# Moving the bias residual subtractions to GpSimd, and two reorderings around the expert stage, in a float32 decoder layer

**Profile.** One profiled execution on the slowest core, in us unless ns is written; L12 is line 12 of the kernel. 1 busy time (PEld: TensorE's weight loads), 2 busy tenths in 40 slices (PEclk: granted clock), 3 DMA queues, 4 the chain that ended last, 5 costly groups with the idle time before them and its releaser, 6 DMA issues.

```text
span 1168.2 us, 11892 instructions
## 1 busy us (share of the span) xinstructions
PE 1095.1 (94%) x5049; PEld 508.6 (44%) x5049; DVE 298.3 (26%) x406; ACT 234.3 (20%) x302; POOL 15.2 (1%) x34
## 2 busy tenths in 40 slices
PE   6999999999999999989898989898989999999987
PEld 5987887633333333323232323232323232333335
DVE  4656676511111111112020202020202020202045
ACT  4564734201111010102010201020102010102033
POOL 1000000000000000000000000000000000000001
PEclk9999999999999999999999999999999999999999
DMA  9852457999999999999999999999999999999990
GB/s 303 293 217 108 178 218 296 418 422 428 433 430 430 433 432 430 431 430 430 434 432 432 431 431 433 431 431 432 434 432 431 431 431 431 426 429 425 427 399 36
DMA packets 27611, 449.18 MB, mean 385 GB/s; under 512 B 3103, under 2 KB 6843, under 8 KB 9948
## 3 DMA queue, kind: packets, MB, share of 16 engines
q1 hardware_dynamic: 26144, 444.89, 90.4%
q10 hardware_dynamic: 956, 2.36, 0.7%
q0 software_dynamic: 480, 1.47, 0.3%
HBM read 447.64 MB, written 1.07 MB: 384 GB/s over the span
## 4 chain that ended last, share of the span: by engine, by line
PE 70%; DMA 26%; ACT 1%; DVE 1%; issue 1%; SPq 0%; DVEq 0%; POOLq 0%; POOL 0%; ACTq 0%
PE ps L1490 40%; DMA ring<-in_w_moe 25%; PE ps L1163 6%; PE ps L1165 6%; PE ps L1164 6%; PE ps L1446 5%; PE ps L1568 2%; PE ps L1527 1%; PE ps L1454 1%; ACT stage L715 1%; DMA ring<-in_w_in 1%; PE ps L1246 1%; PE ps L1578 1%; PE ps L1497 1%; PE ps L1519 1%
## 5 line engine op out<-in xcount | busy, mean ns | idle before, releaser
L1490 PE MATMUL ps<-ring,xt 128*64 128x512 f32 x2048 | 452.3, 599 | 35.0 <-DMA ring<-in_w_moe 35.0
L1490 PEld LDWEIGHTS ps<-ring,xt 128*64 128x64 f32 x2048 | 145.0, 138 | 335.0 <-issue 281.3
L1490 PE MATMUL ps<-ring,stage 128*64 128x512 f32 x1024 | 227.0, 595 | 9.2 <-ACT stage L715 9.0
L1090 DVE TENSOR_SCALAR work<-ps 128x512 f32<-128x512 f32 x32 | 22.0, 687 | 443.2 <-PE ps L1490 443.2
L1490 PEld LDWEIGHTS ps<-ring,stage 128*64 128x64 f32 x1024 | 73.6, 137 | 140.1 <-issue 136.6
L710 ACT ACTIVATE work<-work 128x512 f32<-128x512 f32 x32 | 20.0, 626 | 516.9 <-DVE work L1090 516.9
L1104 DVE TENSOR_TENSOR h<-h,ps 128x1024 f32<-128x1024 f32 x30 | 36.6, 1221 | 258.7 <-PE ps L1568 258.2
L803 DVE TENSOR_TENSOR w_lo<-ring,w_hi 128x2048 fp32r<-128x2048 f32 (+1 forms) x29 | 65.3, 2253 | 40.1 <-ACT w_hi L532 40.0
L1163 PE MATMUL ps<-w_hi,x_hi 128*128 128x512 f32 (+1 forms) x160 | 62.1, 388 | 0.2 <-issue 0.2
L1164 PE MATMUL ps<-w_hi,x_lo 128*128 128x512 f32 (+1 forms) x160 | 60.7, 379 | 0.0
L1165 PE MATMUL ps<-w_lo,x_hi 128*128 128x512 f32 (+1 forms) x160 | 60.7, 379 | 0.0
(11 more groups left out here) (199 smaller groups left out, 814.2 us busy)
## 6 DMA issues: line engine op xcount, KB each, us to landing
ring<-in_w_moe SPq DMA_DIRECT2D x72, 4096.0 KB, 28.0
ring<-in_w_moe SPq DMA_DIRECT2D x47, 2048.0 KB, 20.6
ring<-in_w_in SPq DMA_DIRECT2D x10, 2048.0 KB, 8.3
ring<-in_w_out SPq DMA_DIRECT2D x2, 2048.0 KB, 7.2
ring<-in_w_ple_gate SPq DMA_DIRECT2D x4, 1024.0 KB, 29.5
ring<-in_w_in SPq DMA_DIRECT2D x3, 1024.0 KB, 10.0
ring<-in_w_gmlp_out SPq DMA_DIRECT2D x1, 2048.0 KB, 7.7
ring<-in_w_moe SPq DMA_DIRECT2D x2, 1024.0 KB, 30.7
```

The source lines that it names most:

```text
L1090: eng.tensor_scalar(glu[:, s, :], bank(s), LIMIT, None, ALU.min).then_inc(glu_ready, 1)
L1490: last = eng.matmul(o[r, :], x[:, r], w[:, e, cw, n0:n0 + BLKN], start=False, stop=stop, skip_group_check=True)
```

**Timings so far.**

| what | before |
|---|---|
| median of 3 runs | 1170.18 us (1170.01 to 1170.47) |
| the profiled execution | 1170.01 us, span 1168.2 us |
| TensorE busy | 1095.1 us (94%) |
| VectorE busy | 298.3 us (26%) |
| ScalarE busy | 234.3 us (20%) |
| GpSimd busy | 15.2 us (1%) |
| chain that ended last | PE 70%, DMA 26% |
| granted TensorE clock, mean | 0.993 |

**Task.**

```python
n = rmsnorm(h)
z = n @ W_in                      # q, k, v, u, v, two branch gates
h += (sigmoid(g_A) * A @ W_A + sigmoid(g_G) * G @ W_G) @ W_out
# per expert, for the tokens that chose it
gu = xe @ w_gate_up[e] + b_gate_up[e]
glu = minimum(gu[:, :1024], 7.0); lin = clip(gu[:, 1024:], -7.0, 7.0)
y = (glu * sigmoid(1.702 * glu) * (lin + 1.0)) @ w_down[e] + b_down[e]
h += sum(softmaxed_gate * y)
h += sigmoid(rmsnorm(h) @ W_pg) * (p @ W_pp)
out = rmsnorm(h)
```

**Modification.** The two residual subtractions of the bias move from VectorE to GpSimd, where they stand behind the loads of the layer norm's gains; both are now one operation of 3,072 columns, and so is ScalarE's first copy. `pick_for(0, 0)` moves from before the normalisation of the first half to behind the first selection of gates. In the last pair `gate_high(0)` stands before the copy of the second half of `ysb`, not behind it.

```diff
-BIAS_CUT = [slice(0, 3 * D // 2), slice(3 * D // 2, 3 * D)]
...
         pool.dma_start(lnb, a["ln_v_b"][0].partition_broadcast(P)).then_inc(ln_in, 16)
 
+        for k, rows in enumerate((slice(0, 2 * E), slice(0, E))):
+            pool.wait_ge(bias_part, k + 1)
+            pool.tensor_tensor(work[rows, :], work[rows, :], bias[rows, :], ALU.subtract).then_inc(bias_rest, 1)
...
             if k:
-                eng.wait_ge(bias_rest, k + 1)
+                eng.wait_ge(bias_rest, k)
             else:
                 eng.wait_ge(bias_in, 96)
             rows = slice(0, (3 - k) * E)
-            for part in (BIAS_CUT if k == 0 else [slice(0, 3 * D)]):
-                eng.activation(bias[rows, part], work[rows, part], ACT.Copy).then_inc(bias_part, 1)
+            eng.activation(bias[rows, :], work[rows, :], ACT.Copy).then_inc(bias_part, 1)
...
                 if u == 2:
-                    eng.wait_ge(bias_part, 4)
+                    eng.wait_ge(bias_part, 3)
...
             eng.activation(ysb[:, 0:BLKN], bank(4), ACT.Copy).then_inc(y_ready, 1)
+            if ends:
+                gate_high(0)
             eng.wait_ge(moe_free, pair * LOADS + (TURN + LOADS))
             eng.activation(ysb[:, BLKN:], bank(5), ACT.Copy).then_inc(y_ready, 1)
             if ends:
-                gate_high(0)
                 gate_high(1)
...
         for p in range(3, W_V):
             low(p)
-            if p == W_V - 2:
-                for k, part in enumerate(BIAS_CUT):
-                    rows = slice(0, 2 * E)
-                    eng.wait_ge(bias_part, k + 1)
-                    eng.tensor_tensor(work[rows, part], work[rows, part], bias[rows, part], ALU.subtract).then_inc(
-                        bias_rest, 1)
...
         low(W_V)
-        eng.wait_ge(bias_part, 3)
-        eng.tensor_tensor(work[0:E, :], work[0:E, :], bias[0:E, :], ALU.subtract).then_inc(bias_rest, 1)
...
         eng.wait_ge(small_in, 80)
-        pick_for(0, 0)
         eng.wait_ge(h_ready, 1)
...
         select_gates(0, 0)
+        pick_for(0, 0)
 
         eng.wait_ge(all_ranked, 1)
```

More of the change, by code:

```diff
@@ L971, in _ @@
         eng.wait_ge(gmoe_in, 16)
-        def pick_for(e, q):
-            eng.tensor_copy(picked[:, q, :].rearrange("p (e s) -> p e s", e=2),
-                            pick[:, bass.ds(e, 2)].unsqueeze(2).to_broadcast([3 * E, 2, CAP])).then_inc(pick_ready, 1)
         eng.wait_ge(small_in, 80)
-        pick_for(0, 0)
         eng.wait_ge(h_ready, 1)
@@ L1024, in _, with pick_for @@
         second_normalised(1)
+        def pick_for(e, q):
+            eng.tensor_copy(picked[:, q, :].rearrange("p (e s) -> p e s", e=2),
+                            pick[:, bass.ds(e, 2)].unsqueeze(2).to_broadcast([3 * E, 2, CAP])).then_inc(pick_ready, 1)
         def select_rows(pair, q):
```

**Forecast.** The prediction took the experts' weight stream to bound the kernel from 493 to 1123 us. It summed 1170.2 + 3.0 + 2.0 - 0.7 = 1174.5 us, and forecast 1174.0 us, range 1170.0 to 1178.0.

**Outcome.** Slower: a run takes 0.75% more time than it did.

| what | before | after |
|---|---|---|
| median | 1170.19 us (1170.01 to 1170.47, 4 runs) | 1179.34 us (1176.67 to 1180.58, 4 runs) |
| span of the profiled execution | 1168.2 us | 1178.1 us |
| ratio after to before | | 1.0075, 95% interval 1.0057 to 1.0093 |
| granted TensorE clock, mean | 0.993 | 0.987 |
| GpSimd busy | 15.2 us | 29.2 us |

The changed kernel is 9.15 us slower in the median, 9.9 us in the profiled execution. Two places make up these 9.9 us.

A forecast was written before the change was run, and what follows sets the result against it.

The forecast's parts named there:

- the late start of the experts is free: At the first expert pair: moving the pick starts it about 3.5 us later, at no cost because the weight stream is saturated.
- A stall in the projection stage reaches the end whole: Projection stage, 30 to 100 us: a TensorE stall delays weight buffer release and the experts' weight stream, so all reaches the end.
- GpSimd against VectorE: Projection stage: whichever of the two starts first holds the shared port for its whole instruction, so a GpSimd subtraction delays VectorE.
- The length: Projection stage: duration of GpSimd's first bias subtraction, between 3.4 and 10.8 us, taken as 7.
- the first stall of TensorE: Projection stage: VectorE's piece ends at 50.3 us where TensorE wanted it at 47.3, costing 3.0 us.
- The second stall of 2.0 us: Projection stage: the second subtraction also delays TensorE, with about 1 us more slack, costing 2.0 us.
- The sum of this part, 5.0 us: Projection stage: the two forecast TensorE stalls together, 3.0 and 2.0 us.
- The condition given for no slowdown: Projection stage: a subtraction not holding VectorE off, or under 4.5 us, leaves 1169.5 us; chance of same time 0.25.
- The 0.7 us at the end: Last pair: the gate copy starts one evacuation of 0.6 to 0.9 us earlier, saving 0.7 us.
- the late landing: Last pair: exception to the 0.7 us gain, if the gate copy's weights land late.

**Why the prediction was wrong.**

It forecast the right direction, 1174.0 us with a range up to 1178.0 us; measured were 1179.34 us against 1170.19 us, a loss of 9.15 us where 3.8 us were forecast. Its own sum gave 1174.5 us; the 0.5 us between the two has no reason in it.

**The main cause.** The change holds TensorE up at two places, and both delays reach the end. Behind the gate selection, the first expert pair waits 3.34 us for `picked`, the tile with which TensorE adds the biases, starts at half the clock, and so releases the first weight slots late; the ring is full, the weight stream runs dry for some 5 us, and with the pick moved alone the kernel took 1175.06 us against 1170.51 us. In the projection stage GpSimd's bias subtraction of 6.05 us holds a VectorE piece off, and TensorE stands still for 2 to 4.5 us; with everything but the pick's move the kernel took 1173.59 us against 1170.41 us. On the chip that ran that kernel the whole change cost 6.4 us, so the pick's move added 3.3 us to the 3.2 us of the rest. Measured singly, on another chip, the pick's move cost 4.6 us and the subtractions 1.5 us. In the trace with the loss of 9.9 us, the start of the experts added 5.9 us and the projection stage left 4.1 us. Why the shares differ so between chips and executions is open. The start of GpSimd's subtraction goes along with the idle time of TensorE behind it: 1.97 and 2.28 us where it started at 39.8 and 40.2 us, 3.53 and 4.52 us where it started at 41.5 us.

**The step that failed: "the late start of the experts is free".** The prediction counted a delay of 3.5 us behind the gate selection and let it vanish, since the stream showed a full DMA share there and TensorE caught it up only at 493 us. The delay was of that size, 3.34 us of idle time and 4.3 us up to the first expert product, but it cost 4.6 us at the end with the pick moved alone. A full DMA share tells that the engines move data now, not that more loads are queued. All ten slots had been asked for; the next load waited for the first slot that TensorE would release. The kernel before shows it in a dip of the DMA share to 0.88 at 236 to 238 us, and in a wait of SyncE's queue for TensorE of 16.8 us, which became 22.7 us. That TensorE catches the stream up at 493 us was read the wrong way round too: up to there TensorE sets the pace with pairs of 53.6 us and uses up the filled ring, behind it the stream does with 58.3 us. A delay of both at the start moves both: with the pick moved alone TensorE first waited long for weights at 498.46 us, before at 493.74 us.

**"A stall in the projection stage reaches the end whole": right.** With the subtractions alone on GpSimd, the traced execution began its first expert pair 6.7 us later than before and ended 6.7 us later.

**The clock was left out.** The sum of the prediction has no term for it. After each idle time of 2.28 us and more in these two stages the granted clock fell to the level of 1.2 GHz (0.50 to 0.54 in the lowest window of 2 us). The first 128 products took 29.18 us in the changed kernel and 27.62 us before. With the same wait filled by 14 products into a free bank the clock stayed at 1.00, those products took 27.62 us, and the median was 1.7 us lower, though the intervals of the two ratios overlap. At 1.97 us of idle time no fall was seen. Idle time is not the only thing that goes before a fall: in the execution with the filled wait the clock was at 0.54 and 0.61 from 222 to 226 us with TensorE not idle there, and what brought that on is open. The Trainium skill, page "TensorE: Matmul & The Clock Gate", section "What's actually happening", gives the two levels as 1.2 and 2.4 GHz, and the traces agree, with granted clocks of 0.50 and 1.00.

**GpSimd against VectorE: right.** A GpSimd subtraction that starts first holds a VectorE operation with two operands in SBUF until it ends: issued at 43.69 us, the VectorE piece ended 2.15 us behind the subtraction's end at 47.51 us, its own length being 2.29 us. The Trainium skill, page "SBUF — State Buffer", section "Who interferes with whom", says that the one issued first keeps the shared pair for the whole instruction; this trace agrees in both directions, since at 51.26 us VectorE was 0.13 us ahead and GpSimd's subtraction took 8.06 us, not 6.05 us. Cut into parts of 384 columns the subtraction cost the VectorE piece 0.3 us instead of 3.7 us.

**Its sizes.** The length was taken as 7 us and was 6.05 us; the first stall of TensorE as 3.0 us and was 3.53 us, with some 1.7 us of low clock behind it. The second stall of 2.0 us did not occur in the profiled execution, because VectorE was ahead by 0.13 us; in the run with the subtractions alone it did (a VectorE piece of 8.13 us, and 1.0 us of idle TensorE). The sum of this part, 5.0 us, came close to the 5.2 us of the trace by errors that cancelled; over the runs it was less, with medians 1.5 to 3.2 us above before. The condition given for no slowdown, a subtraction under 4.5 us, is a little loose: started at 41.0 us, one of 4.5 us lets the VectorE piece end at 47.8 us, still 0.5 us behind the 47.3 us at which TensorE wanted it.

**The 0.7 us at the end: not there.** The gate copy was moved ahead of the second half's evacuation, but its weights land at the end of the same saturated stream. It waited 0.82 us for them and started 1.42 us behind the first half's copy, before 1.37 us. From that copy to the end passed 38.4 us before and 38.5 us after. The prediction named the late landing as an exception; it was the case. Before, the copy had started without a wait in the trace, which only shows that its weights had landed by then. This part was not run alone.

**What to carry to other kernels.**

A busy DMA share is not a backlog: before calling a late consumer free, find how many slots of the ring are still free, or how long the queue that issues the loads waits for that consumer. An operation moved off an engine that nobody waited for bought nothing here and held a neighbour: GpSimd and VectorE took turns by whole instructions, so a long GpSimd operation with such a VectorE partner goes where VectorE has nothing that TensorE needs, and not in the middle of a chain that feeds it. A tiny operation that gates TensorE belongs ahead of the long scalar chain; its place cost the idle time and the low clock behind it.

**What was not expected of the hardware.**

Cutting GpSimd's subtraction into eight parts made it longer, 12.7 us against 6.05 us, as VectorE held some of the parts up: the first three took 0.9 us each, the fourth 2.96 us. And the order of issue decides who pays: of two meetings at 51 us, VectorE issued 0.13 us ahead in one and lost nothing, and in the other, 0.86 us behind, its 2.3 us became 8.13 us.
